# Hybrid encoder layer on eight cores: the transpose of the normalised residual moves from TensorE and ScalarE to transposing DMAs

**Profile.** The page is one execution under the profiler, slowest core; times in us unless marked ns, Lnnn a source line. Parts: engine busy times, 40 slices in busy tenths (PEclk is TensorE's granted clock), DMA queues, the critical chain, the costliest instruction groups (busy, mean ns, idle before and its releaser), DMA issues.

```text
span 2011.7 us, 27676 instructions; the slowest of 8 cores (2004.7 to 2011.7 us)
## 1 busy us (share of the span) xinstructions
PE 1825.6 (91%) x9048; PEld 825.2 (41%) x9048; DVE 1328.2 (66%) x1461; ACT 1247.5 (62%) x1279; POOL 376.9 (19%) x586
## 2 busy tenths in 40 slices
PE   4666699999899999999997758999988999999998
PEld 2322244444444444444552223444344444444443
DVE  3779854434879889854556996444268898888222
ACT  4699889997454444423537998999944544544111
POOL 4500201232211111102430011023231111111000
PEclk9887899999999999999998879999999999999999
DMA  9200100033835545527551000000475545543332
GB/s 238 41 1 0 32 15 20 19 59 76 249 84 57 63 51 60 61 62 220 161 121 46 1 16 22 20 19 18 82 191 164 59 51 64 56 55 63 105 105 105
DMA packets 142139, 147.54 MB, mean 73 GB/s; under 512 B 100912, under 2 KB 107824, under 8 KB 142000
## 3 DMA queue, kind: packets, MB, share of 16 engines
q0 software_dynamic: 109728, 47.07, 20.1%
q1 hardware_dynamic: 32272, 98.71, 15.2%
HBM read 156.89 MB, written 33.69 MB: 95 GB/s over the span
## 4 chain that ended last, share of the span: by engine, by line
PE 75%; ACT 6%; issue 6%; DVE 6%; DMA 4%; POOL 2%; DVEq 0%; SPq 0%; ACTq 0%; POOLq 0%
PE ps L791 30%; PE ps L807 13%; PE ps L707 11%; PE ps L732 11%; PE ps L582 3%; DVE h1t L1426 2%; PE ps L570 2%; PE ps L605 1%; DMA xt<-x 1%; DMA w_in_f<-w_in 1%; PE ps L539 1%; ACT a L1065 1%; ACT ra L1043 1%; PE ps L688 1%; DMA hr<-out 1%
## 5 line engine op out<-in xcount | busy, mean ns | idle before, releaser
L791 PE MATMUL ps<-hnT,wupb 128*128 128x512 bf16 x2816 | 608.8, 379 | 2.7 <-ACT hnT L1101 2.7
L1091 ACT ACTIVATE PT<-ps 128x1536 bf16<-128x1536 f32 x342 | 469.0, 1477 | 25.8 <-PE ps L707 20.8
L791 PEld LDWEIGHTS ps<-hnT,wupb 128*128 128x128 bf16 x2816 | 275.2, 98 | 333.8 <-issue 3.0
L1110 ACT ACTIVATE acc<-ps,CST 128x1024 f32<-128x1024 f32 x176 | 211.3, 1201 | 273.3 <-PE ps L791 273.3
L732 PE MATMUL ps<-PT,VA 128*128 128x512 bf16 x1024 | 277.6, 378 | 4.3 <-DVE KT L1370 2.2
L707 PE MATMUL ps<-QT,KT 96*128 96x512 bf16 x1024 | 276.7, 378 | 1.3 <-ACT QT L1075 1.2
L1448 DVE SCALAR_TENSOR_TENSOR acc<-ps,CST,acc 128x1023 f32<-128x1023 f32 (+1 forms) x176 | 225.3, 1280 | 51.9 <-ACT acc L1110 47.2
L1452 DVE SCALAR_TENSOR_TENSOR acc<-ps,CST,acc 128x1023 f32<-128x1023 f32 (+1 forms) x176 | 225.8, 1283 | 18.7 <-DVE acc L1448 0.5
L1756 POOL DMA_DIRECT2D wupb<-w_up x88 | 78.1, 894 | 467.0 <-PE ps L791 418.7
L1158 ACT ACTIVATE ysq<-yo 128x1024 bf16<-128x1024 f32 x32 | 33.8, 1056 | 209.0 <-DVE yo L1472 209.0
L807 PE MATMUL ps<-wdbA,actT 128*128 128x512 bf16 x704 | 160.1, 379 | 0.0
(11 more groups left out here) (181 smaller groups left out, 2290.2 us busy)
## 6 DMA issues: line engine op xcount, KB each, us to landing
wupb<-w_up POOLq DMA_DIRECT2D x88, 256.0 KB, 6.4
xt<-x SPq DMA_DIRECT2D x32, 512.0 KB, 8.5
xr<-x SPq DMA_DIRECT2D x32, 512.0 KB, 5.7
out<-h1t SPq DMA_DIRECT2D x32, 512.0 KB, 3.9
hr<-out SPq DMA_DIRECT2D x32, 512.0 KB, 4.6
out<-yo SPq DMA_DIRECT2D x32, 512.0 KB, 3.0
rden<-den_rows SPq DMA_DIRECT2D x64, 128.0 KB, 2.9
wdbA<-w_down POOLq DMA_DIRECT2D x22, 256.0 KB, 7.2
```

The costliest lines, as they stand in the source:

```text
L791: i = e.matmul(bank(part * 4 + t), wupb[j % 2][:, k, part * 128:(part + 1) * 128], hnT[:, k, t * 512:(t + 1) * 512], start=k == 0, stop=k ...
L1091: e.activation(out=PT[u % 3][:, 0:n, :], in_=PS[:, 3 * (u % 2):3 * (u % 2) + n, :], func=AF.Exp).then_inc(*EXPD.tick(s, u))
L1110: i = e.activation(out=acc[part][:, hf * HT:(hf + 1) * HT].rearrange("p (a b) -> p a b", a=2), in_=PS[:, part * 4 + hf * 2:part * 4 + hf * ...
```

**Starting point.**

| what | value |
|---|---|
| median of three runs | 2016.2 us (2015.24, 2016.2, 2265.36) |
| profiled execution: time from first to last instruction of its slowest core (the span; no other time is recorded for it) | 2011.7 us |
| spans of the eight cores | 2004.7 to 2011.7 us |
| busy, whole span: TensorE, VectorE, ScalarE, GpSimd | 91%, 66%, 62%, 19% |
| output projection of the first sequence | about 499 to 571 us |
| busy in 545 to 555 us: TensorE, VectorE, ScalarE | 9.68, 9.48, 4.27 us |
| granted TensorE clock in 545 to 555 us | 1.00 |
| one block's eight transposes on TensorE (line 779) | 0.61 us |
| one copy on ScalarE (line 1101) | 0.99 us |

**Task.**

```python
def hybrid_mixer(xn, ...):               # RG-LRU heads beside MLA attention heads
    ...
    y = jnp.concatenate([rms_norm(y_lru, grp_norm_lru_g), rms_norm(y_mla, grp_norm_mla_g)], axis=-1)
    return y @ w_o

def conv_glu_ffn(xn, w_up, ffn_conv_w, ffn_conv_b, w_down):
    u = xn @ w_up
    u = depthwise_conv(u, ffn_conv_w, ffn_conv_b, FFN_CONV_LEFT)
    g = u[..., :D_FF]
    val = u[..., D_FF:]
    return (jax.nn.silu(g) * val) @ w_down

def reference(x, ...):                   # x: (16, 2048, 1024) float32
    h = x
    for l in range(DEPTH):
        h = h + hybrid_mixer(rms_norm(h, ln_mix_g[l]), ...)
        h = h + conv_glu_ffn(rms_norm(h, ln_ffn_g[l]), w_up[l], ...)
    return rms_norm(h, final_norm_g)
```

**Modification.** SP issues one transposing DMA for each block, from hn straight to hnT, after the store of the following block's h1t and the load of xr. TensorE's transposes and ScalarE's copies are gone, and with them the use of PSUM bank 7 in this stage. VectorE's normalisation waits for the transposing DMA of two blocks earlier in place of TensorE's transpose. TensorE's first three tiles of the up-projection follow the last block's projection directly.

```diff
--- before.py
+++ after.py
@@ -312,8 +312,7 @@
     HTS = sig("h1_ms")
     HRS = sig("h1_rstd")
     HN = sig("hn_done")
-    HTP = sig("hn_transposed")
-    HNT = sig("hnT_done")
+    HNT = [sig(f"hnT_in{i}", 16) for i in range(2)]
 
     UPM = sig("up_mm")
     UC0 = sig("ffn_tap1")
@@ -430,6 +429,10 @@
 
             def load_xr(s, blk):
                 e.dma_start(out=xr[blk % 4][:, :], in_=x[s, tk(blk), :]).then_inc(*XRD[blk % 4].tick(s, blk))
+
+            def transpose_hn(s, blk):
+                e.wait_ge(*HN.at(s, blk))
+                e.dma_start_transpose(out=hnT[:, :, tk(blk)], in_=hn[blk % 2][:, :]).then_inc(*HNT[blk % 2].tick(s, blk))
 
             def output_projection(s):
                 if s > 0:
@@ -454,6 +457,9 @@
                     e.dma_start(out=out[s, tk(blk), :], in_=h1t[blk % 4][:, :]).then_inc(*H1O[blk % 4].tick(s, blk))
                     if blk + 4 < NB:
                         load_xr(s, blk + 4)
+                    if blk > 0:
+                        transpose_hn(s, blk - 1)
+                transpose_hn(s, NB - 1)
 
             def ffn_down(s):
                 e.wait_ge(*HN.at(s, NB - 1))
@@ -770,14 +776,6 @@
                     for c in range(4):
                         i = e.matmul(bank((0, 3, 5)[u % 3] + g), (yTl if g == 0 else yTm)[:, c, tk(blk)], w_o_b[:, g * 4 + c, n * 512:(n + 1) * 512], start=c == 0, stop=c == 3)
                 i.then_inc(*OMM.tick(s, blk, n))
-
-            def h_transpose(s, blk):
-                e.wait_ge(*HN.at(s, blk))
-                if blk > 0:
-                    e.wait_ge(*HNT.at(s, blk - 1))
-                for c in range(8):
-                    i = e.transpose(bank16(7)[:, c * 128:(c + 1) * 128], hn[blk % 2][:, c * 128:(c + 1) * 128], IDENT[:, :])
-                i.then_inc(*HTP.tick(s, blk))
 
             def up_tile(s, j, part, t):
                 if j > 0:
@@ -908,23 +906,20 @@
                     if u == NU - 2:
                         group_mm(s, 0)
                     attention(s, u)
-                for blk in range(NB + 2):
+                for blk in range(NB):
                     if blk == 6:
                         group_mm(s, 1)
-                    if blk < NB:
-                        o_mm(s, blk, 0)
-                        o_mm(s, blk, 1)
-                    if blk == NB:
-                        e.wait_ge(*WUP[0].at(s, 0, 1))
-                        e.wait_ge(*HNT.at(s, 11))
-                        up_tile(s, 0, 0, 2)
-                    if blk == NB + 1:
-                        e.wait_ge(*H1.at(s, NB - 1, 0))
-                        up_tile(s, 0, 0, 0)
-                        up_tile(s, 0, 0, 1)
-                    if blk >= 2:
-                        h_transpose(s, blk - 2)
-                e.wait_ge(*HNT.at(s, NB - 1))
+                    o_mm(s, blk, 0)
+                    o_mm(s, blk, 1)
+                e.wait_ge(*WUP[0].at(s, 0, 1))
+                e.wait_ge(*HNT[0].at(s, 10))
+                e.wait_ge(*HNT[1].at(s, 11))
+                up_tile(s, 0, 0, 2)
+                e.wait_ge(*H1.at(s, NB - 1, 0))
+                up_tile(s, 0, 0, 0)
+                up_tile(s, 0, 0, 1)
+                e.wait_ge(*HNT[0].at(s, NB - 2))
+                e.wait_ge(*HNT[1].at(s, NB - 1))
                 for j in range(NJ):
                     up_mm(s, j)
                 e.wait_ge(*WDA.at(s, NJA - 1))
@@ -1095,10 +1090,6 @@
                 if blk > 0:
                     e.wait_ge(*HSQ.at(s, blk - 1))
                 e.activation(out=sqj[:, :], in_=h1t[blk % 4][:, :], func=AF.Square, accum_out=H1S[:, blk:blk + 1]).then_inc(*HSQ.tick(s, blk))
-
-            def h_evacuate(s, blk):
-                e.wait_ge(*HTP.at(s, blk))
-                e.copy(out=hnT[:, :, tk(blk)], in_=bank16(7).rearrange("p (c t) -> p c t", c=8)).then_inc(*HNT.tick(s, blk))
 
             def up_tap1(s, j, part, hf):
                 jj = part * NJ + j
@@ -1222,11 +1213,8 @@
                 k_evacuate(s, 7)
                 for u in range(NU):
                     attention(s, u)
-                for blk in range(NB + 2):
-                    if blk < NB:
-                        h_square(s, blk)
-                    if blk >= 2:
-                        h_evacuate(s, blk - 2)
+                for blk in range(NB):
+                    h_square(s, blk)
                 for j in range(NJ):
                     up_tap1(s, j, 0, 0)
                     up_tap1(s, j, 0, 1)
@@ -1432,7 +1420,7 @@
             def h1_normalize(s, blk):
                 e.wait_ge(*HRS.at(s, blk))
                 if blk >= 2:
-                    e.wait_ge(*HTP.at(s, blk - 2))
+                    e.wait_ge(*HNT[blk % 2].at(s, blk - 2))
                 e.scalar_tensor_tensor(out=hn[blk % 2][:, :], in0=h1t[blk % 4][:, :], scalar=H1R[:, blk:blk + 1], in1=BC[:, :], op0=ALU.mult, op1=ALU.mult).then_inc(*HN.tick(s, blk))
 
             def up_taps(s, j, part):
```

**Forecast.** VectorE set the block at 4.2 us, with added transposes overfilling the DMA engines: 12 to 24 us plus a 1 to 3 us tail per sequence, 26 to 54 over both. Predicted 2058 us, between 2012 and 2130.

**Outcome.** Change in run time: +0.63%.

The changed kernel takes 2027.91 us (median of 4 runs, 2025.28 to 2030.05) where the kernel before takes 2016.26 us: ratio 1.0063, 95% interval 1.0048 to 1.0078. It is slower, by 0.6%, or 11.7 us. Medians here are over all runs of a kernel and ratios over its fast runs alone, since some runs, such as the one of 2265.36 us of the kernel before, are much slower than the others whatever the kernel.

The account below looks back on a forecast made before the run.

Parts of the forecast that it names:

- What stayed the pace-setter: Output projection blocks: VectorE's five operations keep 4.2 us a block; freeing TensorE and ScalarE gains a few us at best.
- the pace of the middle blocks: Twelve output-projection blocks that also load xr: each transpose adds 2 to 3 us, block 5.2 to 6.2 us.
- the 59 ns: Time per packet from the small-packet queue, applied to a transpose's 1024 pieces of 256 bytes: 3.8 us.
- the forecast's own sum: Output projection block: stores and loads fill 3.15 of 4.22 us of DMA time, and the transpose's time comes on top.
- The forecast's way to the other side: Transpose runs near the plain rate, fits free DMA time, lands within 7.2 us; only the tail is paid, about 2018 us.
- the tail: End of the output projection: a DMA of 5 to 7 us replaces transpose and copy, matmuls resume 1 to 3 us later.
- a second limit: Output projection: with two hn buffers VectorE waits when a transpose lands later than 7.2 us, each queuing behind a 5.6 us load.

**Why the forecast was right in direction and wrong in size.**

The forecast was 2058 us, 42 us slower; measured were 2027.9 us, 11.7 us slower. The main cause of the 11.7 us is that VectorE waits, in the first blocks of the output projection, for one of the two buffers of hn, whose transposing DMA lands after up to 13.6 us beside the weight loads: 9.2 us over both sequences.

**What stayed the pace-setter.** The forecast said that VectorE sets a block's length, so that taking the transposes from TensorE and the copies from ScalarE gains nothing there. Right: the middle blocks take 4.22 us before and after, though ScalarE has 28.8 us less work over the kernel.

**The step that failed: the pace of the middle blocks.** The forecast read the DMA engines as 74.6% full, gave a transpose 2 to 3 us on top, and made the block 5.2 to 6.2 us, 12 to 24 us a sequence. Measured: 32.1 us from the eighth to the last normalisation in the first sequence of either kernel, and 32.4 against 32.1 us in the second. Two things were off. The size: a transpose of 256 KB adds 1056 packets and 27.6 us of engine time (17.8% of 16 x 2027.6 us less 15.2% of 16 x 2011.7 us, over 32), so 26 ns a packet and 1.7 us on sixteen engines; the 59 ns were those of another kind of packet, the software queue's. And the reading, which matters more: with 1.7 us the forecast's own sum, 3.15 + 1.7, still gives a block of 4.9 us, and 4.22 were measured. The share is the time that packets took, and here it was no capacity that ends at 100%. The middle blocks run at 101% with no longer block, with every transpose issued twice the share reached 110%, and in the kernel before it was already 133.6% from 500 to 505 us (core 4: 71.2 and 62.4% of its two queues). What decides is whether the transpose has landed when VectorE wants its buffer, 7.2 us after the normalisation that filled it ended. From the seventh to the eleventh block it landed 5.6 us after that in the mean of the cores, and later than 7.2 us in 3 of 80 cases, all in the second sequence. With every transpose issued twice it was 9.9 us, of which 5.2 passed before SP had issued the second one, and the block became 5.1 us. The forecast's way to the other side, that the transpose fits into the middle blocks and only the tail is paid, 2018 us, was right for these blocks, but it did not have the early stall.

**The main cause.** The forecast named the buffers as a second limit, but spread it over the stage. It bites in the first blocks, and hardly elsewhere. There the transposing DMAs run beside the four weight loads that GpSimd issues ahead of the stage, and the first lands after 13.1 us in the slowest core (the longest of each core is 10.8 to 13.6 us). VectorE waits for its buffer, and the first three normalisations take 13.7 and 12.7 us instead of 8.4 and 8.8: 9.2 us over both sequences, most of the 11.7. Three runs show it. With the loads moved into the later blocks the early stall was gone and a stall of 5 us stood in the later blocks. The kernel before, with the same move, took 2014.05 us and had no such stall in either place: 8.4 and 8.8 us for the first three normalisations, 32.1 us from the eighth to the last. With four buffers of hn and the loads where they were the stall was gone and the kernel took 2019.3 us against 2014.9 of before. The Trainium skill, "DMA: Bandwidth & Descriptors", under "Queues, rings and completion order", says that a DMA engine takes turns between the queues that have work for it, packet by packet; the landings agree with that, 11.3 us at the median beside the software queue's packets and 6.3 us without them, but no run here shows the turns themselves.

**The tail.** This is the stretch from the last normalisation to the up-projection's tiles that need it. The forecast made the restart of TensorE 1 to 3 us later, by a DMA of 5 to 7 us. This step failed too: the restart came 1.0 us sooner after the last normalisation began (4.7 against 5.7 us). The last DMA lands after about 3.1 us, with no residual loads beside it, where before the transpose had stood in TensorE's order behind sixteen matmuls. The tail still costs 1.4 and 1.5 us, measured to VectorE's seventh tap operation, by something that the forecast did not have: TensorE idles for 4.96 us in place of 1.35 us, the granted clock falls to 0.50, and the first tiles run at 1.2 GHz. With twenty matmuls in the wait the clock stayed at 1.00 and the tail was 2.4 us shorter. The Trainium skill, "TensorE: Matmul & The Clock Gate", under "HAM oscillation — how this bites in real kernels", says that a wait for a DMA can let the clock fall so that the next piece starts slow; the trace agrees, with 0.50 after 4.96 us of waiting for the transposing DMA.

**What stays open.** With four buffers the kernel is still 4.4 us slower than before. The tail explains about 3 us of it, and 1.1 and 1.4 us lie between the third and the eighth normalisation. Of these, 0.6 and 0.9 us go with VectorE's wait for the DMA that brings the attention's denominators, which lands about 1 us later than before; the other 0.6 and 0.5 us are waits for TensorE, whose cause no run tells. (In that trace the stretch between the two stages is 1.7 us shorter than before, so the sum comes out above 4.4 us.) Why one more transpose for each block lengthens the block, by the DMA engines or by SP's issues, is open as well.

**What to carry to other kernels.**

Before work is moved to DMA, find the stretch in which another queue is full, and ask how many buffers its consumer has: here it was the late landings at the start of each sequence, not sixteen slower blocks, that cost most of the time. A DMA share near 100% is not a limit by itself; compare the time from the filled buffer to the landing, the wait for the issuing queue included, with the time that the buffers allow. And where a DMA replaces work of TensorE, look at the clock after the wait, since it can cost more than the wait saves.

**What the runs showed of the hardware.**

- A transposing DMA of a 128x1024 bf16 tile from SBUF to SBUF was 1056 packets, 1024 of them of 256 bytes and 32 of 4, of 26 ns each in the mean.
- From issue to landing it took about 3.1 us at the end of the stage, where no residual loads run; 3.6 to 8.4 us, 5.5 in the mean, beside 1 MB of stores and loads a block; and 9.1 to 13.6 us for the first of a sequence, beside four 256 KB loads in packets of 256 bytes on the software queue.
- Its issue held SP for 1.2 to 1.5 us as a rule, against 0.34 us for a 512 KB store. Beside the weight loads the second one of the first sequence held it for 4.94 us, and the next store was issued at 515.85 and not at 510.8 us.
- The DMA share, which adds up the time that packets took, went to 110% of sixteen engines over 20 us and to 133.6% over 5 us.
